# Four transformer layers on one core: the split activations h, u, f and b at other SBUF addresses, one set for each layer

**Profiler page.** How to read it: one execution, slowest core, us unless ns; L and a number is a source line. 1 busy time by engine, 2 the same in 40 slices (tenths; PEclk the granted TensorE clock), 3 DMA queues, 4 the chain that set the end, 5 groups by cost and what they waited for, 6 DMA issues and landing times.

```text
span 2116.1 us, 36942 instructions
## 1 busy us (share of the span) xinstructions
PE 2080.5 (98%) x14236; PEld 1916.5 (91%) x14236; DVE 1496.3 (71%) x2161; ACT 987.6 (47%) x1501; POOL 392.7 (19%) x288
## 2 busy tenths in 40 slices
PE   8999999999999999999999999999999989999998
PEld 7999999999999999999877888888888988999998
DVE  5876888877777899978988524897533466866554
ACT  4444456544445566553245523432232245755453
POOL 0330203210511213224101102130010031121020
PEclk8999999999999999999999999999999999999999
DMA  7876767686675666664544322456632244564552
GB/s 285 293 253 199 253 221 250 239 288 214 213 239 197 212 199 216 197 233 132 184 165 146 108 85 87 137 182 229 197 101 91 81 158 160 203 214 160 183 186 100
DMA packets 109594, 396.36 MB, mean 187 GB/s; under 512 B 12408, under 2 KB 13056, under 8 KB 109056
## 3 DMA queue, kind: packets, MB, share of 16 engines
q1 hardware_dynamic: 108160, 389.99, 54.7%
q0 software_dynamic: 1280, 4.20, 0.6%
HBM read 393.09 MB, written 1.05 MB: 186 GB/s over the span
## 4 chain that ended last, share of the span: by engine, by line
PE 84%; DVE 11%; DMA 2%; ACT 2%; issue 1%; POOL 0%; DVEq 0%; SPq 0%; POOLq 0%; ACTq 0%
PE bank L486 21%; PE bank L488 21%; PE bank L487 21%; DVE w_lo L1435 5%; PE bank L587 2%; PE bank L585 2%; PE bank L586 2%; DMA stage<-in_stream 1%; PE bank L661 1%; PE bank L658 1%; DVE stage L1456 1%; PE bank L606 1%; DVE rstd L1453 1%; PE bank L509 1%; PE bank L877 1%
## 5 line engine op out<-in xcount | busy, mean ns | idle before, releaser
L1435 DVE TENSOR_TENSOR w_lo<-stage,w_hi 128x1024 fp32r<-128x1024 f32 x536 | 705.0, 1330 | 457.2 <-ACT w_hi L1004 456.9
L1004 ACT ACTIVATE w_hi<-stage 128x1024 fp32r<-128x1024 f32 x536 | 565.7, 1059 | 849.0 <-PE bank L488 599.9
L486 PE MATMUL bank<-h_hi,w_hi 128*128 128x256 f32 (+1 forms) x2560 | 788.5, 308 | 6.8 <-DVE w_lo L1435 4.1
L487 PE MATMUL bank<-h_lo,w_hi 128*128 128x256 f32 (+1 forms) x2560 | 782.9, 306 | 0.0
L488 PE MATMUL bank<-h_hi,w_lo 128*128 128x256 f32 (+1 forms) x2560 | 782.9, 306 | 0.0
L486 PEld LDWEIGHTS bank<-h_hi,w_hi 128*128 128x128 f32 x2560 | 489.8, 191 | 36.5 <-DVE w_lo L1435 7.4
L487 PEld LDWEIGHTS bank<-h_lo,w_hi 128*128 128x128 f32 x2560 | 489.8, 191 | 21.6 <-issue 0.5
L488 PEld LDWEIGHTS bank<-h_hi,w_lo 128*128 128x128 f32 x2560 | 489.7, 191 | 21.5
L1456 DVE SCALAR_TENSOR_TENSOR stage<-stage,cvec 128x1024 f32<-128x1024 f32 x188 | 253.8, 1351 | 4.2 <-DMA stage<-in_stream 1.7
L486 PE MATMUL bank<-f_hi,w_hi 128*128 128x256 f32 (+1 forms) x448 | 147.3, 329 | 0.0
L488 PE MATMUL bank<-f_hi,w_lo 128*128 128x256 f32 (+1 forms) x448 | 146.7, 327 | 0.0
(11 more groups left out here) (254 smaller groups left out, 3272.2 us busy)
## 6 DMA issues: line engine op xcount, KB each, us to landing
stage<-in_stream SPq DMA_DIRECT2D x728, 512.0 KB, 4.3
bias<-in_bias POOLq DMA_DIRECT2D x16, 256.0 KB, 3.2
X<-in_x SPq DMA_DIRECT2D x2, 1024.0 KB, 7.0
cvec<-in_cvec SPq DMA_DIRECT2D x3, 512.0 KB, 4.1
decay<-in_decay SPq DMA_DIRECT2D x1, 1024.0 KB, 5.4
out<-X SPq DMA_DIRECT2D x4, 256.0 KB, 2.1
rope<-in_rope SPq DMA_DIRECT2D x2, 256.0 KB, 4.9
wsgu<-in_wsgu SPq DMA_DIRECT2D x2, 256.0 KB
```

The lines of the kernel that those rows point to most:

```text
L486: mm(out, w_hi[:, slot, w], xh[:, c, 0:T], start=first, stop=False)
L487: mm(out, w_hi[:, slot, w], xl[:, c, 0:T], start=False, stop=False)
L1004: A(w_hi[:, m % NR, :], stage[:, n % NS, :], ACT.Copy).then_inc(hi_ready, 1)
L1435: do(V.tensor_tensor(w_lo[:, m % NR, :], stage[:, n % NS, :], w_hi[:, m % NR, :].bitcast(F32), ALU.subtract), unit_done, done_value(n))
```

**Timings so far.**

- median of three runs: 2116.12 us (2115.95 to 2117.84)
- span of the profiled execution: 2116.1 us
- TensorE matmul, busy: 2080.5 us, 98%, 14236 matmuls
- TensorE weight load, busy: 1916.5 us, 91%
- VectorE, busy: 1496.3 us, 71%
- ScalarE, busy: 987.6 us, 47%
- GpSimd, busy: 392.7 us, 19%
- granted clock of TensorE: 0.8 or 0.9 of full in the first of 40 slices, full after it

**Task.**

```python
def first_block(...):            # layers 0 and 1
    for l in range(2):
        h = rmsnorm(x, norm1_g[l]) * (1.0 + sc1) + sh1
        x = x + g1 * token_mix(h, w_in[l], w_fourier[l], w_ret[l], w_out[l])
        h = rmsnorm(x, norm2_g[l]) * (1.0 + sc2) + sh2
        x = x + g2 * conv_ffn(h, ffn_up[l], conv_w[l], conv_b[l], ffn_down[l])
    return rmsnorm(x, final_g)

def second_block(...):           # layers 2 and 3; the context is carried on only out of layer 2
    for l in range(2):
        # p, u, vs, q, k, v, gates = a @ w_in[l], from x (and from the context)
        # pooling, gated chunk mixing and neighbourhood attention, then
        h = h + g1 * (gp * (pool_o @ w_po) + gs * (sgu_o @ w_so) + ga * (attn_o @ w_ao)) @ w_o
        h = h + g2 * jnp.square(jax.nn.relu(modulate(rms_norm(h, norm2_g[l]), sh2, sc2) @ w1)) @ w2
    return rms_norm(h, final_g)
```

**Modification.**

`h` gets a pair of views for each layer, that overlap in SBUF, at edge + 704, 576, 512 and 640 bytes, where edge is 128 modulo 512: so 320, 192, 128 and 256 modulo 512 for layers 0 to 3. The small tiles half_sum, ccol, vsum, vmean, MUL and idle go ahead of them. What lies behind h moves up by 256 to 704 bytes, and the start of the phase area, `ph`, by 256, from 448 to 192 modulo 512. `u` gets 0 and 256 modulo 512 (layers 0 and 1, 448 before), `f` 192 and 288, `b` 192 and 0 (layers 2 and 3), and `r` and the other tiles of that area go with `ph` to 192. No instruction is added or taken away; each use of the views gets the index of its layer.

```diff
-        h_hi = sb("h_hi", [P, DC, T2], F32R)
-        h_lo = sb("h_lo", [P, DC, T2], F32R)
-        cols = sb("cols", [P, NCOL])
-        cvec = sb("cvec", [P, 2, D])
+        edge = where[0]
         half_sum = sb("half_sum", [P, 4])
         ccol = sb("ccol", [P, DC])
         vsum = sb("vsum", [P, 2, 2, 2])
         vmean = sb("vmean", [P, 2, 2, 2])
+        MUL = sb("MUL", [P, 2, 2, 2, DC])
+        idle = sb("idle", [1, 16])
+        def operands(name, shape, at):
+            tiles = {a: sb(name if n == 0 else f"{name}_{n}", shape, F32R, a) for n, a in enumerate(sorted(set(at)))}
+            return [tiles[a] for a in at]
+
+        HBYTES = DC * T2 * 4
+        h_at = [edge + off for off in (704, 576, 512, 640)]
+        assert where[0] <= min(h_at)
+        h_hi = operands("h_hi", [P, DC, T2], h_at)
+        h_lo = operands("h_lo", [P, DC, T2], [at + HBYTES for at in h_at])
+        where[0] = max(h_at) + 2 * HBYTES
+        cols = sb("cols", [P, NCOL])
+        cvec = sb("cvec", [P, 2, D])
         MOD = sb("MOD", [P, 2, 2, MODC])
-        MUL = sb("MUL", [P, 2, 2, 2, DC])
...
-        idle = sb("idle", [1, 16])
...
-        ph = where[0]
+        ph = where[0] + 0
...
-        u_hi = sb("u_hi", [P, FC, S], F32R, ph)
-        u_lo = sb("u_lo", [P, FC, S], F32R, ph + 22 * KB)
+        u_at = [ph + off for off in (320, 64)]
+        u_hi = operands("u_hi", [P, FC, S], u_at)
+        u_lo = operands("u_lo", [P, FC, S], [at + 22 * KB for at in u_at])
...
-        b_hi = sb("b_hi", [P, 4, T2], F32R, ph + 40 * KB)
-        b_lo = sb("b_lo", [P, 4, T2], F32R, ph + 48 * KB)
+        b_at = [ph + 40 * KB + off for off in (0, 0, 0, 320)]
+        b_hi = operands("b_hi", [P, 4, T2], b_at)
+        b_lo = operands("b_lo", [P, 4, T2], [at + 8 * KB for at in b_at])
...
-        f_hi = sb("f_hi", [P, 16, T2], F32R, ph)
-        f_lo = sb("f_lo", [P, 16, T2], F32R, ph + 32 * KB)
+        f_at = [ph + off for off in (0, 0, 0, 96)]
+        f_hi = operands("f_hi", [P, 16, T2], f_at)
+        f_lo = operands("f_lo", [P, 16, T2], [at + 32 * KB for at in f_at])
...
-                hh, hl = h_hi[:, :, 0:S], h_lo[:, :, 0:S]
+                hh, hl = h_hi[L][:, :, 0:S], h_lo[L][:, :, 0:S]
...
-                feature_block(L, "dn0", u_hi, u_lo, S, lambda i: pe.wait_ge(s["uu_ready"], L * (FC // 2) + i + 1))
+                feature_block(L, "dn0", u_hi[L], u_lo[L], S, lambda i: pe.wait_ge(s["uu_ready"], L * (FC // 2) + i + 1))
```

More of the change, by code:

```diff
@@ L780, in _ @@
                 scores(3)
-                fh, fl = h_hi[:, :, S:T2], h_lo[:, :, S:T2]
+                fh, fl = h_hi[L][:, :, S:T2], h_lo[L][:, :, S:T2]
                 def fourier_ready(i):
@@ L802, in _ @@
                     feature_block(L, f"up{b}", hh, hl, S, nothing)
-                feature_block(L, "dn0", u_hi, u_lo, S, lambda i: pe.wait_ge(s["uu_ready"], L * (FC // 2) + i + 1))
-                feature_block(L, "dn1", u_hi, u_lo, S, nothing,
+                feature_block(L, "dn0", u_hi[L], u_lo[L], S, lambda i: pe.wait_ge(s["uu_ready"], L * (FC // 2) + i + 1))
+                feature_block(L, "dn1", u_hi[L], u_lo[L], S, nothing,
                               before={4: lambda: norm_sums(2, "c1")} if L == 1 else None)
@@ L811, in _ @@
                 if L == 2:
-                    half_passes(L, "pu", h_hi, h_lo, [(ctx_part, (2, "c1")), (x_part, (2, "n1"))],
+                    half_passes(L, "pu", h_hi[L], h_lo[L], [(ctx_part, (2, "c1")), (x_part, (2, "n1"))],
                                 hooks={(0, 0, 2): lambda: norm_sums(1, "nf"), (0, 3, 0): lambda: norm_sums(2, "n1")}, fresh=(1,))
                 else:
-                    feature_block(L, "pu", h_hi, h_lo, T, h_ready(L, "n1"), after_norm=(L, "n1"),
+                    feature_block(L, "pu", h_hi[L], h_lo[L], T, h_ready(L, "n1"), after_norm=(L, "n1"),
                                   before={3: lambda: norm_sums(3, "c1")})
-                token_block(L, "vs", h_hi, h_lo, nothing, width=2 * P)
-                feature_block(L, "q", h_hi, h_lo, T, nothing)
+                token_block(L, "vs", h_hi[L], h_lo[L], nothing, width=2 * P)
+                feature_block(L, "q", h_hi[L], h_lo[L], T, nothing)
                 def rotated(name, src, blk):
@@ L831, in _ @@
                     pe.wait_ge(s["loaded2"], 64)
-                feature_block(L, "k", h_hi, h_lo, T2, lambda i: pe.wait_ge(s["h_ready"], HREADY[L, "n1" if L == 2 else "c1"] + DC),
+                feature_block(L, "k", h_hi[L], h_lo[L], T2, lambda i: pe.wait_ge(s["h_ready"], HREADY[L, "n1" if L == 2 else "c1"] + DC),
                               before={3: lambda: rotated("rq", q2, "q")})
@@ L858, in pool_and_mix @@
                         close_group(last, g)
-                token_block(L, "v", h_hi, h_lo, nothing)
+                token_block(L, "v", h_hi[L], h_lo[L], nothing)
                 pool_and_mix()
@@ L937, in run @@
                     if name[0] == "g":
-                        feature_block(L, name, h_hi, h_lo, T, nothing)
+                        feature_block(L, name, h_hi[L], h_lo[L], T, nothing)
                     elif name[0] == "p":
@@ L942, in pool_ready @@
                                 wait_taken(pe, grp(L, "pool", c))
-                        feature_block(L, name, b_hi, b_lo, T, pool_ready)
+                        feature_block(L, name, b_hi[L], b_lo[L], T, pool_ready)
                     else:
-                        feature_block(L, name, b_hi, b_lo, T, lambda i: pe.wait_ge(s["b_ready"], 2 * (L - 1)), k0=2)
+                        feature_block(L, name, b_hi[L], b_lo[L], T, lambda i: pe.wait_ge(s["b_ready"], 2 * (L - 1)), k0=2)
                 for p in range(PAIRS):
@@ L960, in attention_ready @@
                         wait_taken(pe, grp(L, f"O{PAIRS - 1}"))
-                feature_block(L, "ao0", b_hi, b_lo, T, attention_ready)
-                feature_block(L, "ao1", b_hi, b_lo, T, nothing)
-                feature_block(L, "wo0", h_hi, h_lo, T, lambda i: pe.wait_ge(s["mm_ready"], 4 + DC * (L - 2) + 2 * i + 2))
+                feature_block(L, "ao0", b_hi[L], b_lo[L], T, attention_ready)
+                feature_block(L, "ao1", b_hi[L], b_lo[L], T, nothing)
+                feature_block(L, "wo0", h_hi[L], h_lo[L], T, lambda i: pe.wait_ge(s["mm_ready"], 4 + DC * (L - 2) + 2 * i + 2))
                 if L == 2:
-                    split_units(L, "wo1", h_hi, h_lo, 0, hooks={(1, 1, 0): lambda: norm_sums(2, "n2")})
+                    split_units(L, "wo1", h_hi[L], h_lo[L], 0, hooks={(1, 1, 0): lambda: norm_sums(2, "n2")})
                 else:
-                    feature_block(L, "wo1", h_hi, h_lo, T, nothing)
+                    feature_block(L, "wo1", h_hi[L], h_lo[L], T, nothing)
                     norm_sums(L, "n2")
@@ L972, in _ @@
                         if L == 2 and b == 0:
-                            half_passes(L, "f0", h_hi, h_lo, [(x_part, (2, "n2")), (ctx_part, (2, "c2"))],
+                            half_passes(L, "f0", h_hi[L], h_lo[L], [(x_part, (2, "n2")), (ctx_part, (2, "c2"))],
                                         hooks={(0, 2, 0): lambda: norm_sums(2, "c2")})
                         else:
-                            feature_block(L, f"f{b}", h_hi, h_lo, T, h_ready(L, "n2") if b == 0 else nothing,
+                            feature_block(L, f"f{b}", h_hi[L], h_lo[L], T, h_ready(L, "n2") if b == 0 else nothing,
                                           after_norm=None if b else (L, "n2"))
                     base = 32 * (L - 2) + 16 * half
-                    feature_block(L, f"d{half}0", f_hi, f_lo, T, count("ff_ready", base))
+                    feature_block(L, f"d{half}0", f_hi[L], f_lo[L], T, count("ff_ready", base))
                     if L == 2 and half:
-                        split_units(L, "d11", f_hi, f_lo, 4, hooks={(1, 5, 0): lambda: norm_sums(3, "n1")})
+                        split_units(L, "d11", f_hi[L], f_lo[L], 4, hooks={(1, 5, 0): lambda: norm_sums(3, "n1")})
                     else:
-                        feature_block(L, f"d{half}1", f_hi, f_lo, T, nothing)
+                        feature_block(L, f"d{half}1", f_hi[L], f_lo[L], T, nothing)
                 if L == 3:
@@ L1057, in highs @@
                     act.wait_ge(s["t_ready"], base + c + 1)
-                    A(h_hi[:, c, tok], tt[:, c % 4, tok], ACT.Identity,
+                    A(h_hi[layer][:, c, tok], tt[:, c % 4, tok], ACT.Identity,
                       bias=MOD[:, layer % 2, v, shift + c:shift + c + 1]).then_inc(s["hhi_ready"], 1)
@@ L1085, in first_norm @@
                     act.wait_ge(s["t_ready"], c + 1)
-                    A(h_hi[:, c, 0:S], tt[:, c % 4, 0:S], ACT.Identity, bias=MOD[:, 0, 0, c:c + 1]).then_inc(s["hhi_ready"], 1)
+                    A(h_hi[0][:, c, 0:S], tt[:, c % 4, 0:S], ACT.Identity, bias=MOD[:, 0, 0, c:c + 1]).then_inc(s["hhi_ready"], 1)
                 first_units(4)
@@ L1119, in _ @@
                     wait_filled(act, g)
```

(46 more changed lines are left out.)

**Effect.** The kernel needs nearly the same time, 0.29% less.

The changed kernel takes 2111.22 us (median of 12 runs, 2107.98 to 2115.92) against 2117.31 us (12 runs, 2114.51 to 2119.24): ratio 0.9971, 95% interval 0.9963 to 0.9978, so 6.1 us or 0.3% faster. The profiled execution has a span of 2110.5 us, 5.6 less than before. Its spread of 8 us is wider than the 4.7 us of before, and it goes with the granted clock: the mean clock of the two runs above 2115 us is 0.989 of full, that of the other ten, 2108.0 to 2112.5 us, 0.990 to 0.993.

A forecast was written before the change was run, and what follows sets the result against it. TensorE, busy 98% of the span, was taken to bound the kernel nearly everywhere. Gains of 11.5 and 2.3 us, less 2.2 and 1.5, made 10 us gained: 2106 us, range 2097 to 2119.

The forecast's parts named there:

- That the place of an activation changes the pace of its products: 256-column matmuls: the moving operand's place sets the cost, h at 128 taking 283 ns, u at 448 279.
- 2.4 ns for each of the 4,800 products of h in layers 0 and 1: Products of h, layers 0 and 1: 11.5 us gained if places 320 and 192 are as good as 448.
- Layer 3, 2.3 us: About 1,900 products of h at 256 in layer 3: worth 4.6 us at best, half counted as gain.
- u and f give back 2.2 us: Moving u (1,056 matmuls, 2.5 us) and layer 3's f (768, 1.8 us) may lose time; half counted, 2.2 us.
- 1.5 us for VectorE: Up products: VectorE, busy 19.14 of 20 us, turns some gain into waiting for split weights; 1.5 us taken off.
- The strongest other side: h slow from VectorE and ScalarE work beside it, while u, f, b leave a good place: 2121 us; slower given 0.14.

The follow-up runs named there:

- the second trace: The changed kernel run once more, unedited, for a second trace: one run, 2111.76 us, span 2110.0 us.

**Why the prediction was right in its direction and range, and where its steps failed.**

The main cause, shown: a 256-column fp32r product starts every 120 ns when the streamed operand and the loaded one begin at the same place modulo 512 bytes, as h and the weights did (both at 128), and mostly every 118 or 113 ns when they do not. (The distance is the place of the streamed operand minus that of the loaded one, modulo 512. The one exception is u of layer 0 at 384: 120 ns in one of three traces, 118.7 in the others.) The change gives h the distances 192, 64 and 128 in layers 0, 1 and 3. This took 7.3 + 4.0 + 1.9 = 13.2 us off the products of h in these layers. With h alone moved the kernel took 2109.0 us, 8.8 less than before; with all of the change but the moves of h it took 2117.9, against 2117.8 before. With only the weights moved, so that h got the distance 192, it took 2110.9 against 2116.8.

Forecast were 2106 us, 2097 to 2119, by 10 us gained; measured 2111.2 us, 6.1 us gained, inside the range. Step by step:

- **That the place of an activation changes the pace of its products, read from 283 ns for h beside 279 for u: right in what it foretold, wrong in the cause named.** The prediction took the place of the streamed operand by itself. With all of SBUF shifted by 192 bytes h stood at its new place of layer 0, 320, and the time was unchanged (ratio 1.0000, 0.9990 to 1.0009), at 120 ns each. With only the weights moved and h left at 128, h started every 113 ns in the same stretch. It is the distance between the two.
- **2.4 ns for each of the 4,800 products of h in layers 0 and 1, 11.5 us: the sum, 7.3 + 4.0 = 11.3 us measured, came out by luck.** The 2.4 ns came from counts in 20 us, which take in products that hang over the edges; from start to start the two paces were 120 and 118 ns, 2.2 apart, worth 10.6 us. In the trace of the change the paces were 115.5 ns in the mean in layer 0, where half ran at 113 ns, a second pace that no row before the change showed for h, and 117.8 in layer 1. That is about 15.5 us of pace, and about 4 of them went into waits and the slow starts behind them, which the prediction had put at 1.5. In the second trace of the same kernel the same products gave 6.8 + 2.8 = 9.6 us.
- **Layer 3, 2.3 us: 1.9 measured.** Its distance of 128 gives 118.7 ns.
- **The step that failed most: the 512-column products of h outside layer 2 were left out.** In the input projection and the values the weights stream and h is loaded, and in the keys of layer 3 h streams with 512 columns. The distance counts there as well, and products of 512 columns start most often at the distance 0: every 227 ns, against 229 in layer 0, 233 in layer 1 and 232 or 233 in layer 3 after the change. They took 0.9 + 1.2 + 1.0 = 3.1 us more. Of the 0.9, 0.6 is the granted clock, which was still at its lower level for nine of them, every 427 ns, and for six before. The same effect is what leaving layer 2 at 128 avoids: with the weights moved away from it, layer 2 took 8.9 us more.
- **u and f give back 2.2 us: right in sign, too large.** u cost 1.6 us more in the first trace and 0.9 in the second, f 0.1 us.
- **1.5 us for VectorE: the wait is there, its size is not settled.** TensorE's waits for split weights rose from 5.4 to 8.0 us in the ordinary products and from 7.7 to 8.3 in the input projection, 3.2 us in all; in the second trace they were 7.5 and 6.5, 0.9 us more than before. At 113 ns the 24 products of a unit take 2.7 us, and VectorE, busy 19.90 of 20 us there, leaves little room.
- **The strongest other side, that h is slow for what runs beside it and that the kernel gets slower, fell**: with h alone moved nothing beside it changed, and the kernel took 8.8 us less.

The products listed add up to -13.2 + 3.1 + 1.6 us, and with 0.5 more in layer 2 and 0.2 in f and b to -7.8 us. The span fell by 5.6. The other 2.2 us lie in stretches that do not read these operands, 1.1 us each in the sums of squares and in the first modulation, and there the granted clock differs. The sums of squares of layer 2, first before and then after (length, PE busy and count, clock, DMA share, GB/s):

```profile
1325.00:1345.00 20.00, 17.61 (x139) 1.00 0.32 106
```

```profile
1325.00:1345.00 20.00, 17.62 (x126) 0.91 0.20 70
```

After the change five of these products came every 427 ns, where all had come every 216 before. The traces with all shifted, with h put back and with the weights moved have the same low stretch, the second trace of the change does not, so it does not come of the change. In the first modulation the clock fell 1.0 us earlier than before.

Measured paces by distance, streamed operand minus loaded one modulo 512, in ns from start to start, over all traces and without the products behind a wait (whole numbers are levels or rounded means, the others means over a layer):

| distance | 0 | 64 | 128 | 160 | 192 | 320 | 384 | 448 |
|---|---|---|---|---|---|---|---|---|
| 256 columns | 120 | 118, at times 113 | 118.7 | 117.3 or 118 | 113 or 118 | 118, at times 113 | 118.7 or 120 | not seen |
| 512 columns | 227 | 229 | 233 | not seen | 233 | 229 | 232 | 233 |

Two things stay open. What makes the chip start a product later at some distances was not tested. The Trainium skill, "TensorE: Matmul & The Clock Gate", section "Step-by-step: what each phase is for", says that TensorE has two independent read ports of SBUF, one for the streamed operand and one for the weight load, and that loading the next weights takes no bandwidth from the running matmul. The runs here don't agree with an independence that goes so far: with nothing but the weights moved, the same reads of h went from 120 to 113 ns. Whether it is a shared path or something else, no run tells. And what picks 113 or 118 ns at one distance is not settled: the pace changes at waits and at the borders of blocks, never inside an undisturbed run, and two traces of one program differ in it. The wider spread of the changed kernel does not need this: its two runs above 2115 us had a mean granted clock of 0.989, the others 0.990 to 0.993, and 0.003 of 2110 us is 6 us, an estimate. In the second trace the clock was at 1.2 GHz for 3.4 us right behind a wait of 2.00 us for the split weights, at a place where the kernel before kept its full clock. Whether faster products bring more of such stretches was not tested.

**What to carry to other kernels.**

Where TensorE is the bound and weights are reloaded for each matmul, look at the time from start to start for each pair of operands, and vary the places of the two modulo 512 bytes. Judge by their difference and for each width: 256 columns gain from a difference (192 was best), 512 columns want none, and an operand that is streamed in one block and loaded in another needs both counted. Here the one distance of 192 for h in layers 0, 1 and 3, and no other tile at a new distance, gave 2100.5 us, 0.75% off, more than twice what the change gave. Take more than one trace before crediting a pace to an address, and compare the granted clock of two traces, stretch by stretch, before crediting a leftover to the change.

**What the hardware showed that was not expected.**

- The paces are steady to a nanosecond: 96 products in a row at 120 ns, or at 113 and 114 in turn. They come in levels, and one wait of 0.19 us moved a stretch from 113 to 118 ns, until a wait of 0.12 us, some 120 products later, moved it back.
- A wider matmul is not twice the narrower: at the distance 0, 256 columns take 120 ns and 512 take 227; at 192, 113 and 233. Per column the best distance of one width is the worst or nearly the worst of the other.
